# The heads' output product of an MLA layer as one level of Strassen's algorithm

### Which function is being tuned?

```python
def mla_mixer(x, w_in, q_norm, kv_norm, w_uq, w_ukv, w_o):
    ...
    o = causal_softmax_attention(q, k, v, (MLA_NOPE + MLA_ROPE) ** -0.5)   # (B, S, 16, 128)
    return o.reshape(B, S, MLA_HEADS * MLA_V) @ w_o                        # (512 x 2048) @ (2048 x 2048)

y = mla_mixer(h, ...)
h = layer_norm(ALPHA * h + y, ln_g[i, 0], ln_b[i, 0])
h = layer_norm(ALPHA * h + sq_relu_mlp(h, mlp_w1[i], mlp_w2[i]), ln_g[i, 1], ln_b[i, 1])
```

### What does the change do?

The output product becomes one level of Strassen's algorithm in its Winograd form: two chunks of the contraction by two column halves give four periods, each of seven steps. Heads are paired as h and h + 8, one of each contraction half, so that a pair of heads has all four blocks of the left operand. After each pair ScalarE copies the head outputs to `o_raw`, VectorE forms four sums, ScalarE rounds seven operands, VectorE makes their residuals, and both parts are stored to DRAM (`o_kept`) and loaded again as `o_act`. The weights have their own input, are loaded as blocks b11, b12, b21, b22, and VectorE forms their sums, all residuals, and the evictions into `rows`. The mask is added by VectorE to the scores in PSUM, and the mask product goes. GpSimd makes two weight residuals of the first up block; the first layer norm handles two rows together; some buffers and loads move. The core of the diff:

```diff
+O_CHUNKS = 2
+O_PERIODS = 2 * O_CHUNKS
+O_SLOT = (3, 0, 1, 2, 3, 0, 1, 2, 3, 0, 1, 3, 0, 1)
+LAST_OF_O_SLOT = tuple(max((m for m in range(n) if O_SLOT[m] == O_SLOT[n]),
+                           default=max(m for m in range(UNITS) if O_SLOT[m] == O_SLOT[n]) - UNITS) for n in range(UNITS))
+O_ACT_AT = (0, 8, 16, 64, 112, 56, 48)
+LAST_O = DOWN_EVICTS * (O_PERIODS - 1)
 PLAIN = 2
 PLAIN_STEPS = 8
 PLAIN_SLOT = (2, 3, 0, 1)
...
+        o_raw = sb("o_raw", [P, 8, HT], at=base + 32 * KB)
+        o_hi, o_lo = (sb(f"o_{part}", [P, STEPS, HT], f32r, at=base + (40 + 7 * i) * KB) for i, part in enumerate(("hi", "lo")))
+        o_act = [sb(f"o_act{s}", [P, 2, CK, HT], f32r, at=base + O_ACT_AT[s] * KB) for s in range(STEPS)]
+        o_b11, o_b21, o_b12, o_t3 = (sb(f"o_{name}", [P, 2, HB], at=base + at * KB)
+                                     for name, at in (("b11", 24), ("b21", 72), ("b12", 126), ("t3", 156)))
+        o_b22 = [sb(f"o_b22_{i}", [P, 2, HB], at=base + at * KB) for i, at in enumerate((134, 164))]
         x_raw = sb("x_raw", [P, KD, S], at=load_area)
         latent = sb("latent", [P, 2 * KL, S], at=overlay)
...
@@ -308,16 +349,80 @@
                     sp.wait_ge(up_lo, up_parts(i, 6))
                     load_up(b21[p], i + 2, 3, b21_loaded[p])
-            sp.wait_ge(o_split, HEADS)
+            def load_o(buffer, q, role, loaded):
+                sp.dma_start(buffer[:, :, :], w_out[4 * q + role].rearrange("p (a n) -> p a n", a=2)).then_inc(loaded, 16)
+            def load_o_act(c, s):
+                sp.dma_start(o_act[s][:, :, :, :].bitcast(f32), o_kept[s, :, :, CK * c:CK * c + CK, :]).then_inc(o_act_loaded[s], 16)
+            def load_row(t):
+                sp.dma_start(rows[:, t, :], x[t]).then_inc(rows_loaded[t], 16)
+            sp.wait_ge(o_stored, 32 * CK)
+            load_o(o_b11, 0, 0, o_b11_loaded)
+            for s in range(3):
+                load_o_act(0, s)
+            sp.wait_ge(proj_done, 6 * PAIRS)
+            load_o(o_b21, 0, 3, o_b21_loaded)
+            load_row(0)
+            load_row(1)
+            sp.wait_ge(scored, HEADS)
+            load_o(o_b12, 0, 1, o_b12_loaded)
+            load_o(o_b22[0], 0, 2, o_b22_loaded[0])
+            load_o_act(0, 3)
+            load_o_act(0, 5)
+            sp.wait_ge(pv_done, HEADS)
+            load_row(2)
+            load_row(3)
+            load_o_act(0, 4)
+            sp.wait_ge(w_split, N_HB)
+            load_o(o_b22[1], 1, 2, o_b22_loaded[1])
+            sp.wait_ge(o_stored, 32 * PAIRS)
+            load_o_act(0, 6)
             load_up(b11[0], 0, 0, b11_loaded[0])
             load_up(b12, 0, 1, b12_loaded)
-            load_up(b22[0], 0, 2, b22_loaded[0])
-            sp.wait_ge(w_split, N_HB)
...
@@ -636,31 +745,78 @@
                 for a, b in ((0, 512), (512, SCORE_COLS)):
                     act.activation(pt_hi[:, h, a:b], score_bank(h)[:, a:b], ACT.Copy).then_inc(pt_hi_made, 1)
-            def head_out_hi(pair, h):
+            def head_out(pair, h):
                 act.wait_ge(pv_done, 2 * pair + h + 1)
-                act.activation(act_hi[:, bass.ds(2 * pair + h, 1), :].rearrange("p o s -> p (o s)"), bank[:, 3 * h, :],
-                               ACT.Copy).then_inc(o_hi_made, 1)
-            def attention(pair, ahead):
+                if not (isinstance(pair, int) and pair == 0):
+                    act.wait_ge(o_lo_made, pair)
+                act.activation(o_raw[:, 0:8:7, :] if h == 0 else o_raw[:, 1:7:5, :],
+                               bank[:, 3 * h, :].rearrange("p (a n) -> p a n", a=2), ACT.Copy).then_inc(o_copied, 1)
+            def head_parts_hi(pair):
+                act.wait_ge(o_summed, 4 * pair + 4)
+                if not (isinstance(pair, int) and pair == 0):
+                    act.wait_ge(o_stored, 32 * pair)
+                act.activation(o_hi[:, :, :], o_raw[:, 0:STEPS, :], ACT.Copy).then_inc(o_hi_made, 1)
+            def store_heads(pair, part):
+                made, source = ((o_hi_made, o_hi), (o_lo_made, o_lo))[part]
+                act.wait_ge(made, pair + 1)
+                act.dma_start(o_kept[:, :, part, bass.ds(pair, 1), :].rearrange("s p o n -> p (s o) n"),
+                              source[:, :, :].bitcast(f32)).then_inc(o_stored, 16)
+            def o_weights(q, n):
+                s, ab = o_step_at(q, n // 2), n % 2
+                if s == 0:
+                    act.wait_ge(o_b11_loaded, 16 * (q + 1))
+                if s == 1:
+                    act.wait_ge(o_b21_loaded, 16 * (q + 1))
+                if s == 5:
+                    act.wait_ge(o_b22_loaded[q % 2], 16 * (q // 2 + 1))
+                if s in T_COUNT:
+                    act.wait_ge(o_t_made, 8 * q + (T_COUNT if q else FIRST_T_COUNT)[s] + ab)
+                before = LAST_OF_O_SLOT[n]
+                if before >= 0 or q > 0:
+                    act.wait_ge(o_part, 2 * UNITS * (q if before >= 0 else q - 1) + 2 * (before % UNITS) + 2)
+                else:
+                    act.wait_ge(w_used, N_HB - 2 + min(n, 2))
+                source = (o_b11, o_b21, o_b11, o_b12, o_t3, o_b22[q % 2], o_b21)[s]
+                act.activation(w_hi[:, O_SLOT[n], :], source[:, ab, :], ACT.Copy).then_inc(o_w_hi, 1)
+            def attention(pair, ahead, stream=True):
+                behind = not (isinstance(pair, int) and pair == 0)
+                if behind:
+                    head_parts_hi(pair - 1)
+                    store_heads(pair - 1, 0)
                 exps(pair, 0)
+                if behind:
+                    store_heads(pair - 1, 1)
                 if ahead:
                     query(pair + 1, 0)
+                else:
+                    o_weights(0, 2)
                 exps(pair, 1)
                 if ahead:
                     query(pair + 1, 1)
-                    rope_query(pair + 1)
+                    rope_query(pair + 1, stream)
+                else:
+                    o_weights(0, 3)
                 prob_t_his(pair, 0)
                 if ahead:
                     key(pair + 1, 0)
                     rope_query_hi(pair + 1)
                 prob_t_his(pair, 1)
                 if ahead:
-                    key(pair + 1, 1)
-                head_out_hi(pair, 0)
-                head_out_hi(pair, 1)
+                    key(pair + 1, 1, stream)
+                head_out(pair, 0)
+                head_out(pair, 1)
                 if ahead:
-                    values(pair + 1)
+                    values(pair + 1, stream)
             query(0, 0)
             key_rope_hi()
...
@@ -1080,6 +1260,9 @@
             def maxima(pair, h):
                 dve.wait_ge(scored, 2 * pair + h + 1)
+                dve.tensor_tensor(score_diagonal(h), score_diagonal(h),
+                                  mask.unsqueeze(1).unsqueeze(1).to_broadcast([P, 2, 2, P]), ALU.add).then_inc(score_masked, 1)
+                dve.wait_ge(score_masked, 2 * pair + h + 1)
                 for t in range(TT):
                     at, n = SCORE_AT[t], P * (t + 1)
                     last = dve.reduce_max(row_max[:, h, t:t + 1], score_bank(h)[:, at:at + n], AX.X)
...
-            def head_out_lo(pair, h):
-                dve.wait_ge(o_hi_made, 2 * pair + h + 1)
-                head = bass.ds(2 * pair + h, 1)
-                dve.tensor_tensor(act_lo[:, head, :].rearrange("p o s -> p (o s)"), bank[:, 3 * h, :],
-                                  act_hi[:, head, :].rearrange("p o s -> p (o s)").bitcast(f32), ALU.subtract)\
-                   .then_inc(o_split, 1)
+            def head_sums(pair):
+                dve.wait_ge(o_copied, 2 * pair + 2)
+                dve.tensor_tensor(o_raw[:, 3, :], o_raw[:, 7, :], o_raw[:, 6, :], ALU.add).then_inc(o_summed, 1)
+                dve.tensor_tensor(o_raw[:, 4, :], o_raw[:, 0, :], o_raw[:, 7, :], ALU.subtract).then_inc(o_summed, 1)
+                dve.wait_ge(o_summed, 4 * pair + 1)
+                dve.tensor_tensor(o_raw[:, 2, :], o_raw[:, 3, :], o_raw[:, 0, :], ALU.subtract).then_inc(o_summed, 1)
+                dve.wait_ge(o_summed, 4 * pair + 3)
+                dve.tensor_tensor(o_raw[:, 5, :], o_raw[:, 1, :], o_raw[:, 2, :], ALU.subtract).then_inc(o_summed, 1)
+            def head_parts_lo(pair):
+                dve.wait_ge(o_hi_made, pair + 1)
+                if not (isinstance(pair, int) and pair == 0):
+                    dve.wait_ge(o_stored, 32 * pair)
+                dve.tensor_tensor(o_lo[:, :, :], o_raw[:, 0:STEPS, :], o_hi[:, :, :].bitcast(f32), ALU.subtract)\
+                    .then_inc(o_lo_made, 1)
+            def o_rest_part(q, pos, ab):
+                source = (o_b11, o_b21, o_b11, o_b12, o_t3, o_b22[q % 2], o_b21)[o_step_at(q, pos)]
+                n, made = 2 * pos + ab, (o_w_lo, o_w_lo_b)[ab]
+                dve.wait_ge(o_w_hi, UNITS * q + n + 1)
+                dve.tensor_tensor(w_lo[:, O_SLOT[n], :], source[:, ab, :], w_hi[:, O_SLOT[n], :].bitcast(f32),
```

(268 more changed lines are left out.)

261 lines of the change are left out of this document (144 added, 117 removed).

### What does the profiler show before the change?

One profiled execution on the slowest core, in us unless ns is written; L12 is line 12 of the kernel. 1 busy time (PEld: TensorE's weight loads), 2 busy tenths in 40 slices (PEclk: granted clock), 3 DMA queues, 4 the chain that ended last, 5 costly groups with the idle time before them and its releaser, 6 DMA issues.

```text
span 1865.1 us, 28370 instructions
## 1 busy us (share of the span) xinstructions
PE 1822.7 (98%) x11056; PEld 1637.8 (88%) x11056; DVE 1350.8 (72%) x1686; ACT 894.5 (48%) x1143; POOL 261.8 (14%) x134
## 2 busy tenths in 40 slices
PE   7999999999999999999999999999999999999994
PEld 6879898988888999999999999988888888888883
DVE  3045555521128888888888888889899999999997
ACT  4246666632217655655655655653343334333434
POOL 4333232324431000000000000000011111100003
PEclk9999999999999999999999999999999999999998
DMA  6222121243334565465466456487565474744712
GB/s 219 89 79 74 62 67 56 64 151 101 102 136 147 168 220 195 171 215 205 169 208 214 169 197 222 161 339 299 177 260 221 180 276 165 279 183 186 306 68 91
DMA packets 112720, 321.31 MB, mean 172 GB/s; under 512 B 7184, under 2 KB 64656, under 8 KB 95760
## 3 DMA queue, kind: packets, MB, share of 16 engines
q1 hardware_dynamic: 53280, 256.92, 37.6%
q10 hardware_dynamic: 59376, 63.59, 10.1%
HBM read 253.38 MB, written 67.11 MB: 172 GB/s over the span
## 4 chain that ended last, share of the span: by engine, by line
PE 94%; DVE 3%; ACT 1%; issue 1%; DMA 0%; POOL 0%; SPq 0%; POOLq 0%; DVEq 0%; ACTq 0%
PE bank L1599 31%; PE bank L1603 30%; PE bank L1604 30%; PE bank L1748 1%; DVE w_lo L1328 1%; PE bank L1738 1%; PE bank L1736 1%; PE bank L1631 0%; DMA raw<-weights 0%; DVE acc L1388 0%; POOL acc L515 0%; ACT acc L950 0%; PE bank L1843 0%; PE bank L1740 0%; ACT swap L572 0%
## 5 line engine op out<-in xcount | busy, mean ns | idle before, releaser
L1599 PE MATMUL bank<-up_hi,w_hi 128*128 128x256 f32 x1808 | 512.0, 283 | 3.6 <-DVE w_lo L1206 2.8
L1604 PE MATMUL bank<-up_hi,w_lo 128*128 128x256 f32 x1808 | 511.6, 283 | 0.0
L1603 PE MATMUL bank<-up_lo,w_hi 128*128 128x256 f32 x1808 | 511.6, 283 | 0.0
L920 ACT ACTIVATE w_hi<-d_b 128x1024 fp32r<-128x1024 f32 x192 | 202.0, 1060 | 316.4 <-PE bank L1604 255.3
L1599 PE MATMUL bank<-w_hi,down_act 128*128 128x512 f32 x896 | 349.3, 390 | 2.1 <-DVE acc L1388 1.2
L1599 PEld LDWEIGHTS bank<-up_hi,w_hi 128*128 128x128 f32 x1808 | 347.1, 192 | 4.3 <-DVE w_lo L1206 3.3
L1603 PE MATMUL bank<-w_lo,down_act 128*128 128x512 f32 x896 | 348.6, 389 | 0.0
L1604 PE MATMUL bank<-w_hi,down_act 128*128 128x512 f32 x896 | 348.6, 389 | 0.0
L1603 PEld LDWEIGHTS bank<-up_lo,w_hi 128*128 128x128 f32 x1808 | 347.1, 192 | 0.0
L1604 PEld LDWEIGHTS bank<-up_hi,w_lo 128*128 128x128 f32 x1808 | 347.1, 192 | 0.0
L717 ACT ACTIVATE w_hi<-up_b 128x1024 fp32r<-128x1024 f32 x180 | 186.9, 1054 | 159.2 <-PE bank L1604 131.5
(11 more groups left out here) (165 smaller groups left out, 2761.1 us busy)
## 6 DMA issues: line engine op xcount, KB each, us to landing
up_b<-up_weights SPq DMA_DIRECT2D x128, 512.0 KB, 4.8
d_b<-down_weights SPq DMA_DIRECT2D x64, 1024.0 KB, 5.2
down_act<-acts_kept SPq DMA_DIRECT2D x56, 1024.0 KB, 4.9
raw<-weights SPq DMA_DIRECT2D x82, 512.0 KB, 3.3
acts_kept<-h_hi ACTq DMA_DIRECT2D x32, 896.0 KB, 5.9
acts_kept<-h_lo ACTq DMA_DIRECT2D x32, 896.0 KB, 6.9
x_raw<-x_t SPq DMA_DIRECT2D x8, 512.0 KB, 9.2
rows<-x_rows ACTq DMA_DIRECT2D x4, 1024.0 KB, 7.9
```

The source lines that it names most:

```text
L920: act.activation(w_hi[:, DOWN_SLOT[n], :], source[:, ab, :], ACT.Copy).then_inc(down_hi, 1)
L1599: first_pass = pe.matmul(out_, a_hi, b_hi, start=start, stop=False, skip_group_check=more)
L1603: pe.matmul(out_, a_hi, b_lo, start=False, stop=False, skip_group_check=more)
L1604: return pe.matmul(out_, a_lo, b_hi, start=False, stop=stop, skip_group_check=more)
```

### How fast was the old version?

| what | value |
|---|---|
| time, median of 3 runs (lowest, highest) | 1866.17 us (1865.05, 1866.3) |
| profiled execution's own time, span of its profile | 1866.88 us, 1865.1 us |
| TensorE (PE) busy | 1822.7 us, 98% of the span |
| VectorE (DVE) busy | 1350.8 us, 72% |
| ScalarE (ACT) busy | 894.5 us, 48% |
| GpSimd (POOL) busy | 261.8 us, 14% |
| chain of waits that ended last | PE 94%, DVE 3%, ACT 1% |
| DMA traffic | 321.31 MB |

### What was predicted before the run?

TensorE was taken to bound the kernel where the change acts; -21.6 - 4.5 + 7 + 4 + 4 + 3 = -8 us gave 1858 us, stated as 1857 us, 8 times in 10 between 1847 and 1864.

### What happened to the run time?

New time over old: 1.0073, so slower.

The changed kernel takes 1878.84 us (median of 4 runs, 1878.2 to 1880.91), the kernel before 1865.88 us beside it: a ratio of 1.0073, with a 95% interval of 1.006 to 1.0085. It is 13 us slower, where 9 us faster was forecast. The profiled execution spans 1876.4 us after 1865.1 us.

What follows compares the result with a forecast made beforehand.

Steps and rivals of the forecast that it cites:

- 96 products fewer, 21.6 us: In the output product, Strassen leaves 672 of 768 products; 96 at 0.225 us each take away 21.6 us.
- The mask products, 4.5 us: 64 mask products of 235 ns go from TensorE; at 70 ns each that gives 4.5 us.
- About 1 us of new wait in each of seven pairs, 7 us: In seven pairs, some 3 us of VectorE work ahead of the next query's residual exceeds 1.3 us spare: 7 us.
- 4 us more wait in the last pair: In the last pair, two weight residuals of 1.2 us stand before the softmax's second half: 4 us more wait.
- 4 us in the first output period: The first output period also carries the last pair's sums and residual and the first weight sums: 4 us of wait.
- 3 us at the end: The last output period carries the row statistics and a longer chain to the normalised rows: 3 us.
- The strongest way to a slower kernel: VectorE stays behind in all four output periods, 4 us each, costs 2 us per pair: about 1873 us; slower 0.08.

### Why was the prediction wrong?

The forecast was 1857 us, 9 us less than before; 1878.84 us were measured. The main cause of the slowdown is a collision of VectorE with GpSimd. In six of the eight pairs of heads, the third of the four sums that VectorE now forms of the heads took 2.63 us instead of 0.42, because GpSimd was making a weight residual at that moment. From there to the residual of the next query VectorE had no idle time left, so TensorE waited 2.36 us for that residual, 14.1 us in six pairs. With the same work, but GpSimd's residuals (and ScalarE's roundings that release them) moved to another place in the pair, these waits were 3.8 us and the kernel took 1866.97 us instead of 1878.84; the stretch of the pairs, 17.8 us longer than before the change, was then 3.1 us longer. That takes 14.7 of the 17.8 us.

The second cause is that the output product spent its saving on waits. The products saved are 21.6 us of TensorE's time; the stage became 0.4 us shorter. TensorE idled for 19.5 us of it, after 1.3 us before, and its mean clock was 0.96 instead of 1.00: its busy time fell by 17.0 us, so that, as an estimate from these numbers, 4.6 us went into products at the lower clock. The two large waits were 6.2 us for a weight residual, whose weights were loaded late, and 9.1 us for the normalised rows. With GpSimd's residuals, loads and layer norm reordered, the kernel took 1858.46 us and the stage was 9.7 us shorter than before the change: the saving is real, and less than half of it came through.

So the step that failed is the price of the waits: the forecast's sum had 18 us of them (7 in the pairs, 4 in the last pair, 4 in the first output period, 3 at the end), and TensorE's list of waits grew by 31.1 us, from 8.4 to 39.5; what the lower clock takes was not in the sum at all. Point by point:

- 96 products fewer, 21.6 us: the count and the pace were right (90 products in 20 us in both kernels). That they come off the end holds while TensorE is unbroken, as it was in the stretch that the forecast read, and the changed stage is not.
- The mask products, 4.5 us: too low. With the mask alone moved to VectorE, the kernel took 1856.92 us, 9.3 us less than the kernel before; 6.7 us of that lie in the stretch of the pairs. The forecast took the overlap of a 512-column product off the record of a 128-column one and got 70 ns each. From its first start to the start of what follows, a pair's row of score products took 7.24 us with its eight mask products and 6.35 us without: 0.11 us each, some 7 us for 64, an estimate from these starts. Much of it falls on the product behind: the 384 columns behind one mask product had the next start 0.24 us later, and 0.18 us with the mask alone moved. Beside the head sums the two additions lengthen the row that TensorE waits for: with the mask back on TensorE in the changed kernel, the waits for the query residuals in the pairs fell from 14.1 to 0.2 us and the time to 1871.9 us.
- About 1 us of new wait in each of seven pairs, 7 us: the place was right, the size was not, and this is the first step that failed. Six pairs had such a wait, 2.36 us each. The sum counted two masks and one residual, 3 us, and put the four head sums ahead of them at nothing. At their plain length they would have cost nothing: with GpSimd's work elsewhere they end 0.39 us before the scores arrive that VectorE has to wait for anyway. With the collision they take 3.8 us and end too late. Without it 0.6 us of wait remained in each of the six, which is what the forecast had in mind.
- 4 us more wait in the last pair: 3.7 us there after 1.4 us, so 2.3 us more.
- 4 us in the first output period: 8.1 us, 6.2 of it not for VectorE's extra work but for a load that stood behind another wait in an in-order queue. I had looked at VectorE's load and not at the queue's order. This is the second step that failed.
- 3 us at the end: 10.3 us of waits for the normalised rows after 1.1 us, the third step that failed. VectorE turned to the third token tile only after four gain steps and two residuals that could have waited.
- Not in the sum at all: TensorE's clock. After the waits it fell to its lower level, 0.83 in the window with the 6.2 us wait (1.7 us of products on top of the wait), 0.91 in two windows of the pairs. Two pairs with a wait of 2.4 us in which the clock fell were 36.0 us long, three in which it did not 34.5 us, after 32.75 us in the kernel before.

The strongest way to a slower kernel, some 1873 us, was named as VectorE staying behind in all output periods and 2 us in each pair. The second half came true in six pairs, by luck: its reason, the collision, was not in the forecast. The first did not: from 460 to 540 us TensorE was busy without a gap, with VectorE busy for 71 of the 80 us.

What stays open: how much of the loss the lower clock is by itself, since every run that took a wait away also changed the clock; and whether the 5.6 us that remained at the layer norm can be had. As it stands, the mask alone (1856.92 us) and all of the change with the reorderings (1858.46 us), timed beside each other, are equal within their intervals: against the mask alone, the Strassen form makes the output stage 9.7 us shorter (165.5 after 175.2 us) and the pairs 9.4 us longer (226.0 after 216.6 us). So it has not yet earned anything.

### What carries over to other kernels?

Before work is moved to an engine with idle time, lay out that engine's row from the last thing it receives to the next thing it must deliver, operation by operation, and compare it with the time until the delivery is needed; a busy share of some 54%, as VectorE had in the pairs before the change, says nothing on it. Look also at what GpSimd does in that moment when the new VectorE operations read both operands from SBUF: compare the longest duration of such an operation with its median. And when a queue of loads gets a new wait, everything behind that wait is late, though its own buffer be free: put the loads that need nothing ahead of it.

### What did the runs show of the hardware?

A VectorE operation with both operands in SBUF (the on-chip memory of the operands) stood still while a GpSimd operation on SBUF ran: a sum that started 0.28 us after GpSimd ended 0.28 us after it, and its 0.42 us became 2.63 us; with GpSimd elsewhere all eight were 0.41 or 0.42 us. An operation with one operand in PSUM (where TensorE's products land) kept its length: a residual of the keys that started at 309.31 us, within GpSimd's work from 308.12 to 312.98 us, took 0.68 us as elsewhere. So did the sum that started at 318.49 us, 0.05 us before GpSimd; it is GpSimd that then took 2.63 us instead of 2.38. The lengthening stands in the recorded duration and not in the idle time, so no list of waits names GpSimd. The kernel before shows the same, ahead of any forecast:

```profile
129.22 2.68 DVE L1040 TENSOR_TENSOR rot<-rot,swap 128x512 f32<-128x512 f32 x1
```

The other eight of these sums of two SBUF tiles took 0.69 us; during this one GpSimd worked from 128.96 to 131.36 us, and TensorE waited 1.76 us for the residual behind it, the wait ahead of the pairs. The Trainium skill states this rule in "SBUF — State Buffer", section "Who interferes with whom": a VectorE instruction with two SBUF inputs contends with a GpSimd instruction that reads SBUF, the shared ports are an exclusive lock, and the order of issue decides who blocks. This case's trace agrees, with the 2.63 us.

TensorE's granted clock fell after waits that were short beside the work around them: 0.91 over the 20 us from 180 us, with 2.3 us of idle time in them, and 1.00 over the 20 us from 280 us with 2.4 us of it. The Trainium skill, "TensorE: Matmul & The Clock Gate", part 1, "The HAM clock gate", describes two levels of the clock, 1.2 and 2.4 GHz, with the lower one given to an engine that has been idle; the trace shows the fall, and that it does not follow each wait.
